# Attention jobs of two heads: row halves for the scores, column halves for the second products

### What is the reference?

```python
def attend(q, k, v):
    s = einsum('...qd,...kd->...qk', q, k)        # scaled
    return einsum('...qk,...kd->...qd', softmax(s), v)
# layer 0: context queries see the 256 context keys, latent queries all 512
o_c, o_l = mixer_ab(h_c, h_l, ...)
...
# layer 1, latent queries only
s_n = einsum('bhqd,bhqnd->bhqn', qblk, kg) + rpb_flat[:, rb]   # neighbours, with bias
s_c = einsum('bhqd,bhcd->bhqc', qblk, k_c)                     # context keys
p = softmax(concatenate([s_n, s_c], -1))
o = einsum(p[..., :nk], vg) + einsum(p[..., nk:], v_c)
```

### What does the change do?

A job takes two heads (`attend_pair`). Queries and keys of heads 64 wide lie packed in the row halves of one tile, without zeros, and the two score matmuls contract over 64 rows each. The second products have the values as weights (64 columns) and the transposed probabilities as the moving side, each head into its column half of one bank, so the output is transposed already. The inverse sums are spread over rows by two more matmuls, copied by ScalarE and multiplied in by VectorE. Row buffers and their transposes are gone. Banks are split: four for scores, two for transposes, two for sums. Products follow the transposes one round later instead of two. In the neighbourhood stage the bias buffer is given back right after the last addition instead of after the job's end, and the share of transposed copies on VectorE goes from none to a quarter.

```diff
+    def attend_pair(self, w, q, k, values, nk, bias, first, dst, done, deps, biased=()):
+
+
+        kt = nk // P
+        scores = [w["scores"].next() for _ in range(2)]
+        of = [b.t[:, 0:nk] for b in scores]
+
+        @self.block.tensor
+        def _(pe):
+            for due in self.due(pe, *deps, *[m for b in scores for m in b.free]):
+                pe.wait_ge(*due)
+            for i in range(2):
+                ins = pe.matmul(of[i], q[i], k[i], start=True, stop=True)
+            self.ma = self.pe.mark(ins.then_inc(self.pe.sem, 1))
+        ready = self.ma
+        yield
+        st, probs = w["stat"].next(), [w["prob"].next() for _ in range(2)]
+        st.free, stfree = [], st.free
+        exps = []
+        for i in range(2):
+            @self.block.vector
+            def _(v):
+                for due in self.due(v, ready, *stfree, *deps, *biased):
+                    v.wait_ge(*due)
+                if bias is not None:
+                    for due in self.due(v, self.dve.mark(v.tensor_tensor(of[i][:, first:nk], of[i][:, first:nk], bias[i], ALU.add)
+                                                         .then_inc(self.dve.sem, 1))):
+                        v.wait_ge(*due)
+                self.ma = self.dve.mark(v.tensor_reduce(st.t[:, i:i + 1], of[i], AX.X, ALU.max, negate=True)
+                                        .then_inc(self.dve.sem, 1))
+            top = self.ma
+
+            @self.block.scalar
+            def _(act):
+                for due in self.due(act, top, *probs[i].free):
+                    act.wait_ge(*due)
+                self.ma = self.act.mark(act.activation(probs[i].t[:, 0:nk], of[i], ACT.Exp, bias=st.t[:, i:i + 1],
+                                                       accum_out=st.t[:, 2 + i:3 + i]).then_inc(self.act.sem, 1))
+            exps.append(self.ma)
+            scores[i].free = exps[i:i + 1]
+        yield
+        yield
+        pts, copied = [w["probT"].next() for _ in range(2)], []
+        for i in range(2):
+            b = w["turned"].next()
+
+            @self.block.tensor
+            def _(pe):
+                for due in self.due(pe, exps[i], *b.free):
+                    pe.wait_ge(*due)
+                for c in range(kt):
+                    ins = pe.transpose(b.t[:, c * P:(c + 1) * P], probs[i].t[:, c * P:(c + 1) * P], self.ident)
+                self.ma = self.pe.mark(ins.then_inc(self.pe.sem, 1))
+            probs[i].free = [self.ma]
+            w["turns"] += 1
+            copied.append(self.copy(0 if w["turns"] % w["share"] == 0 else 1, pts[i].t[:, 0:nk], b.t[:, 0:nk], self.ma, *pts[i].free))
+            b.free = copied[i:i + 1]
+
+        @self.block.vector
+        def _(v):
+            for due in self.due(v, exps[1]):
+                v.wait_ge(*due)
+            self.ma = self.dve.mark(v.reciprocal(st.t[:, 4:6], st.t[:, 2:4]).then_inc(self.dve.sem, 1))
+        inverse = self.ma
+        yield
+        b3, spread = w["summed"].next(), w["spread"].next()
+
+        @self.block.tensor
+        def _(pe):
+            for due in self.due(pe, inverse, *copied, *b3.free):
+                pe.wait_ge(*due)
+            for i in range(2):
+                pe.matmul(b3.t[HD2 * i:HD2 * (i + 1), P:2 * P], st.t[:, 4 + i:5 + i].broadcast_to([P, HD2]), self.ident,
+                          start=True, stop=True)
+            for c in range(kt):
+                for i in range(2):
+                    ins = pe.matmul(b3.t[HD2 * i:HD2 * (i + 1), 0:P], values[c][i], pts[i].t[:, c * P:(c + 1) * P],
+                                    start=(c == 0), stop=(c == kt - 1))
+            self.ma = self.pe.mark(ins.then_inc(self.pe.sem, 1))
+        st.free, summed = [self.ma], self.ma
+        for pt in pts:
+            pt.free = [summed]
+        yield
+        sm = self.copy(1, spread.t[:, :], b3.t[:, P:2 * P], summed, *spread.free)
+
+        @self.block.vector
+        def _(v):
+            for due in self.due(v, summed, sm):
+                v.wait_ge(*due)
+            self.ma = self.dve.mark(v.tensor_tensor(dst, b3.t[:, 0:P], spread.t[:, :], ALU.mult).then_inc(self.dve.sem, 1))
+        b3.free = spread.free = [self.ma]
+        done.append(self.ma)
+        yield
+
+    def share_banks(self, w):
+
+
+        bufs = self.banks.bufs
+        w["scores"], w["turned"], w["summed"] = Turn(bufs[0:4]), Turn(bufs[4:6]), Turn(bufs[6:8])
...
-        kbT = K.sb("kbT", [P, KVB, 2, NT2 * P], ctx=ctx)
+        kbT = K.sb("kbT", [P, KVB, NT2 * P], ctx=ctx)
...
-        blank = K.blanked(kbT[:, :, :, :])
...
+        w["prob"] = K.turn(ctx, "prob", 5, [P, 512])
+        w["probT"] = K.turn(ctx, "probT", 4, [P, 512])
+        w["spread"] = K.turn(ctx, "spread", 2, [P, P])
         w["turns"], w["share"] = 0, 2
-        orow = K.turn(ctx, "orow", 2, [P, 4 * VA])
         for b in w["prob"].bufs:
             b.free = [projected]
-        for b in w["probT"].bufs + orow.bufs:
+        for b in w["probT"].bufs + w["spread"].bufs:
             b.free = [(K.pe, K.pe.count), (K.act, K.act.count), (K.dve, K.dve.count)]
+        K.share_banks(w)
         done = {t: [] for t in range(NT2)}
         jobs = []
 
         def grouped_jobs(t):
             nk = 256 if t < 2 else 512
-            rows = HeadRows(K, orow, oT, 4, t, 4, HD2, done[t])
-            for h in range(HB):
-                g = h // (HB // KVB)
-                jobs.append(K.attend(w, qbT[:, h // 2, t * P:(t + 1) * P], kbT[:, g, h % 2, 0:nk],
-                                     [vb[:, i, g, :] for i in range(nk // P)], nk, None, 0, rows, grouped))
+            for j in range(HB // 2):
+                g = 2 * j // (HB // KVB)
+                sides = [slice(64 * i, 64 * i + 64) for i in range(2)]
+                jobs.append(K.attend_pair(w, [qbT[rows, j, t * P:(t + 1) * P] for rows in sides],
+                                          [kbT[rows, g, 0:nk] for rows in sides], [[vb[:, c, g, :]] * 2 for c in range(nk // P)],
+                                          nk, None, 0, oT[:, 4 + j, t * P:(t + 1) * P], done[t], grouped))
 
         def latent_jobs(t):
             nk = 256 if t < 2 else 512
-            rows = HeadRows(K, orow, oT, 0, t, 4, VA, done[t])
-            for h in range(HA):
-                jobs.append(K.attend(w, qaT[:, h, t * P:(t + 1) * P], kaT[:, h, 0:nk],
-                                     [va[:, i, h, :] for i in range(nk // P)], nk, None, 0, rows, latent))
+            for j in range(HA // 2):
+                pair = (2 * j, 2 * j + 1)
+                jobs.append(K.attend_pair(w, [qaT[:, h, t * P:(t + 1) * P] for h in pair], [kaT[:, h, 0:nk] for h in pair],
+                                          [[va[:, c, h, :] for h in pair] for c in range(nk // P)],
+                                          nk, None, 0, oT[:, j, t * P:(t + 1) * P], done[t], latent))
...
-        qT = K.sb("qnT", [P, HC, SEQ], ctx=ctx)
-
-        @block.gpsimd
-        def _(g):
-            for due in K.due(g, *K.settled):
-                g.wait_ge(*due)
-            K.mb = K.pool.mark(g.memset(qT[:, :, :], 0.0).then_inc(K.pool.sem, 1))
-        blank = K.mb
+        qT = K.sb("qnT", [P, HC // 2, SEQ], ctx=ctx)
...
+        w["prob"] = K.turn(ctx, "prob", 6, [P, 512])
+        w["probT"] = Turn([Buf(spare[:, i // 2, 512 * (i % 2):512 * (i % 2 + 1)]) for i in range(4)])
+        w["spread"] = K.turn(ctx, "spread", 2, [P, P])
+        w["turns"], w["share"] = 0, 4
+        for b in w["prob"].bufs + w["probT"].bufs + w["spread"].bufs:
             b.free = [(K.pe, K.pe.count), (K.act, K.act.count), (K.dve, K.dve.count)]
+        K.share_banks(w)
         done = {2 + t: [] for t in range(TT)}
-        rows = [HeadRows(K, orow[t], oT, 0, t, 4, HD2, done[2 + t]) for t in range(TT)]
-
-        def head(h, t):
-            n, i = h // 4, h % 4
-            if t == 0 and i == 0 and n >= 2:
+
+        def pair(j, t):
+            n = j // 2
+            if t == 0 and j % 2 == 0 and n >= 2:
                 add_window(n)
             b, added = fetched[n]
-            yield from K.attend(w, qT[:, h, t * P:(t + 1) * P], kT[:, h // 2, :],
-                                [vn[:, k, h * HD2:(h + 1) * HD2] for k in range(NT2)], 512, b.t[:, i, t, :], SEQ,
-                                rows[t], ready, added)
-            if t == TT - 1 and i == 3:
+            sides = [slice(64 * i, 64 * i + 64) for i in range(2)]
+            job = K.attend_pair(w, [qT[rows, j, t * P:(t + 1) * P] for rows in sides], [kT[rows, j, :] for rows in sides],
+                                [[vn[:, c, (2 * j + i) * HD2:(2 * j + i + 1) * HD2] for i in range(2)] for c in range(NT2)],
+                                512, [b.t[:, 2 * (j % 2) + i, t, :] for i in range(2)], SEQ, oT[:, j, t * P:(t + 1) * P],
+                                done[2 + t], ready, added)
+            next(job)
+            yield
+            next(job)
+            if t == TT - 1 and j % 2 == 1:
                 b.free = [(K.dve, K.dve.count)]
```

(26 more changed lines are left out.)

### What does the profiler show before the change?

One profiled execution on the slowest core, in us unless ns is written; L12 is line 12 of the kernel. 1 busy time (PEld: TensorE's weight loads), 2 busy tenths in 40 slices (PEclk: granted clock), 3 DMA queues, 4 the chain that ended last, 5 costly groups with the idle time before them and its releaser, 6 DMA issues. The chain is left out here.

```text
span 3139.9 us, 34204 instructions
## 1 busy us (share of the span) xinstructions
PE 2900.7 (92%) x14022; PEld 1723.2 (55%) x14022; DVE 1044.5 (33%) x2724; ACT 569.5 (18%) x1272; POOL 205.5 (7%) x369
## 2 busy tenths in 40 slices
PE   7999999999999999999999799999959997898985
PEld 4577647854567647865576455454424564343332
DVE  3444423413443523522464422121131253111112
ACT  1232311101221412102253100000010241000001
POOL 0000230000000000000000000000022020000001
PEclk9999999999999999999999899999979998999998
DMA  5357476343346437342311299999963215999996
GB/s 203 134 168 259 153 222 241 112 147 136 134 141 249 176 110 260 127 164 64 107 55 36 100 415 426 426 426 428 427 255 89 85 50 233 427 429 427 428 427 279
DMA packets 183286, 720.05 MB, mean 229 GB/s; under 512 B 16049, under 2 KB 25233, under 8 KB 158033
## 3 DMA queue, kind: packets, MB, share of 16 engines
q1 hardware_dynamic: 163600, 667.51, 54.3%
q0 software_dynamic: 19232, 50.24, 5.0%
q10 hardware_dynamic: 288, 0.01, 0.0%
HBM read 694.02 MB, written 25.53 MB: 229 GB/s over the span
## 5 line engine op out<-in xcount | busy, mean ns | idle before, releaser
L2429 PE MATMUL bank<-wslot,xgT 128*64 128x512 f32 x1040 | 488.2, 626 | 71.7 <-DMA wslot<-in_moe_w_up 68.3
L2430 PE MATMUL bank<-wslot,xgT 128*64 128x512 f32 x1040 | 488.7, 627 | 0.0
L554 PE MATMUL bank<-h1T,wslot 128*128 128x256 f32 x2176 | 476.4, 381 | 2.3 <-issue 2.2
L554 PEld LDWEIGHTS bank<-h1T,wslot 128*128 128x128 f32 x2176 | 413.1, 191 | 61.8 <-issue 6.0
L2429 PEld LDWEIGHTS bank<-wslot,xgT 128*64 128x64 f32 x1040 | 144.4, 143 | 336.5 <-issue 336.5
L2446 DVE TENSOR_TENSOR hid<-gs,bank 64x512 f32<-64x512 f32 x65 | 67.8, 1043 | 519.2 <-ACT gs L2440 519.2
L2484 PE MATMUL bank<-wslot,aT 128*64 128x512 f32 x1040 | 230.4, 595 | 1.5 <-DVE aT L643 1.5
L2404 PEld LDWEIGHTS bank<-sel,hT 128*128 128x128 f32 x1600 | 186.8, 197 | 39.5 <-issue 25.1
L2404 PE MATMUL bank<-sel,hT 128*128 128x128 f32 x1600 | 193.0, 282 | 14.1 <-DVE sel L2383 14.1
L2430 PEld LDWEIGHTS bank<-wslot,xgT 128*64 128x64 f32 x1040 | 144.4, 143 | 34.3 <-issue 34.3
L2484 PEld LDWEIGHTS bank<-wslot,aT 128*64 128x64 f32 x1040 | 73.0, 137 | 135.0 <-issue 131.3
(11 more groups left out here) (388 smaller groups left out, 3526.3 us busy)
## 6 DMA issues: line engine op xcount, KB each, us to landing
wslot<-in_moe_w_gate SPq DMA_DIRECT2D x65, 2048.0 KB, 16.1
wslot<-in_moe_w_up SPq DMA_DIRECT2D x65, 2048.0 KB, 12.3
wslot<-in_moe_w_down SPq DMA_DIRECT2D x65, 2048.0 KB, 13.2
wslot<-in_w_in SPq DMA_DIRECT2D x36, 2048.0 KB, 8.9
wslot<-in_w_ada SPq DMA_DIRECT2D x24, 2048.0 KB, 8.1
wslot<-in_ffn_w_up SPq DMA_DIRECT2D x20, 2048.0 KB, 9.1
y_rows<-yo POOLq DMA_DIRECT2D x130, 128.0 KB, 7.7
wslot<-in_w_proj_ssd SPq DMA_DIRECT2D x8, 2048.0 KB, 9.3
```

The costliest lines, as they stand in the source:

```text
L554: ins = pe.matmul(b.t[:, 0:width], w[:, k, j * P:(j + 1) * P], xT(k), start=(k == 0), stop=(k == kc - 1))
L2429: pe.matmul(bk.t[other, :], xt.t[:, k, mine], wg[:, k, :], start=(k == 0), stop=(k == KD - 1))
L2430: ins = pe.matmul(bk.t[mine, :], xt.t[:, k, mine], wu[:, k, :], start=(k == 0), stop=(k == KD - 1))
```

### How fast was the old version?

| what | value |
|---|---|
| time, median of 3 (lowest to highest) | 3142.99 us (3139.17 to 3147.56) |
| span of the profiled execution | 3139.9 us |
| PE, PEld, DVE, ACT busy over the span | 92%, 55%, 33%, 18% |
| joint attention, first score to last product | about 1583 to 1690 us; 32 heads over 256 keys, 32 over 512 |
| neighbourhood attention, scores | 2489.4 to 2562.7 us; 32 heads over 512 keys |
| PE waits in 2489 to 2572 us | 5.9 us at L765, in two waits |
| ACT exponential of 512, 256 columns (L728) | 687, 473 ns |
| ACT read of its sum | 195 ns |
| copy of 128x512 (L643 DVE, L637 ACT) | 692, 596 ns |
| bias addition 128x256 (L717 DVE) | 414 ns |

### What was expected?

TensorE bounds both attention stages before the change, the ScalarE and VectorE loop after it. Savings of 13 us (joint), 6 (neighbourhood) and 1 or 2 (set-up), some 21 together, give 3,121 us, within 3,106 to 3,137.

### Did it help?

Run time went down by 0.78%.

| | before | after |
|---|---|---|
| time, median (lowest to highest) | 3141.22 us (3139.17 to 3147.56) | 3118.97 us (3113.35 to 3122.10) |
| ratio, 95% interval | | 0.9922 (0.9910 to 0.9933) |
| span of the profiled execution | 3139.9 us | 3115.2 us |

What follows compares the result with a forecast made beforehand.

Steps and rivals of the forecast that it cites:

- Column and row halves run side by side: Attention matmuls: two half-size products run together, so a grouped pair's scores and all second products fall from 1.7 to 0.86 us.
- Pairs over 256 keys gain nothing: Joint stage: the ScalarE and VectorE loop takes about 2.4 us (before 2.3), so 16 pairs stay near 37 us.
- TensorE needs 2.8 us for a grouped pair and 3.7 for a latent one: Pairs over 512 keys: TensorE's work after the change, 2.8 us also for neighbourhood pairs; latent 96 rows can't pair.
- The chain of ScalarE and VectorE paces every round: Both attention stages: spread copy, multiplication, transposed copy, reductions and exponentials take 3.4 us (joint, 512 keys), 2.4 (256), 3.9 (neighbourhood).
- Joint stage, 13 us saved: Joint stage over 512 keys: 8 grouped pairs at 3.4 and 8 latent at 3.75 take 57 us instead of 70.
- Neighbourhood stage, 6 us saved: Neighbourhood stage: 16 pairs at 3.9 us plus 5 us of window additions take 67 us instead of 73.
- cover for the shorter groups: Neighbourhood stage: the bias fetch starts sooner after its last read, which makes up for shorter groups; no separate saving given.
- Fewer set-up copies, 1 or 2 us: Set-up: fewer copies were to save 1 or 2 us.
- The strongest way to the other side: Both attention stages: loop 0.7 us longer in all 48 rounds and TensorE's clock lowered, 3,155 us; slower was given 0.06.

### Why was the prediction right, and which of its terms were not?

The prediction said 3,121 us, within 3,106 to 3,137, against 3118.97 measured; it had the direction and the size. Its sum (about 21 us: 13 from the joint stage, 6 from the neighbourhood stage, 1 or 2 from set-up copies) is near the 24.7 us between the profiled executions. In part that is luck: the joint stage gave 4.5 us less than its term and the neighbourhood stage 5.8 us more, and the two errors cancel.

**The main cause.** Of the 24.7 us, 20.2 lie in the two attention stages: 8.45 in the joint one and 11.79 in the neighbourhood one. TensorE set the pace of both in the kernel before (busy for all of 1640 to 1660 us, with DMA at 1 GB/s, and in the neighbourhood stage outside two waits), and a pair of heads over 512 keys now costs it less: 4.39 us before (four heads with the transposes of their row buffer took 8.79), 3.32 for a grouped pair (64 wide, scores on row halves) and 3.98 for a latent one (96 wide, scores as before) after. The larger part are the second products on column halves: with them alone back in the old form the 512-key parts of the two stages grew by 16.7 us, some 13 of them at full clock. That kernel took 3144.6 us, 1.0009 of the kernel before (0.9999 to 1.0019), but 12.5 us of its loss lie in the 256-key part, which ran at half clock for some 30 us; where the clock was full again, its rounds were no longer than in the kernel after. The row halves are worth 7.7 us: with the scores over all 128 rows again, the two stages took 104.46 and 72.07 us instead of 100.60 and 68.20. A second cause, apart from TensorE's work, is the earlier return of the bias buffer: put alone on the kernel before, it cut the neighbourhood stage by 5.95 us. Against all this stand 10.2 us of longer emptying, from the last scores of a stage to its output projection. The parts don't add up exactly, since each was taken from or put on another kernel.

**Column and row halves run side by side: right.** It was read from matmuls elsewhere in the kernel, and in the new form the scores of the grouped heads over 512 keys keep TensorE busy for 9.0 us instead of 16.4, their second products for 13.3 instead of 25.2.

**Pairs over 256 keys gain nothing: right.** The part took 35.17 us before and 35.21 after. The reason given, a chain through ScalarE and VectorE, holds for the grouped half of them only: with the copy of the spread sums on VectorE instead of ScalarE these rounds fell from 2.27 to about 2.08 us, while the latent ones stayed at 2.27, which is their matmuls' own sum (0.98 for scores, 0.27 for spread sums, 0.54 for second products, 0.49 for transposes). Four matmuls for the spread sums and the changes of form cost a short pair what the halves save.

**TensorE needs 2.8 us for a grouped pair and 3.7 for a latent one: too low.** It needs 3.32 and 3.98. The matmuls' own times were right; 0.5 and 0.3 us come on top where the form of the tiles changes. With second products in the old form, a latent round has one form throughout and takes 4.45 us for parts of 1.72, 0.11, 1.74 and 0.88. In the kernel after, the same scores take 1.82, the second products 0.97 where eight pieces of 0.107 make 0.86, and the row-half scores of a grouped pair 1.06 where two pieces of 0.43 make 0.86. That it is the change of form and not a wait for VectorE's inverse sums can be read from such a latent round: the inverse sums are ready at 1638.84 us, and the spread sums start at 1639.69. By the Trainium skill (TensorEngine Tiling (Array Packing), Tiling Modes), changing the tiling mode drains TensorE; the traces agree, with 0.1 to 0.2 us at a change and three changes in a grouped round.

**The chain of ScalarE and VectorE paces every round: only partly.** It was reckoned at 3.4 us for a joint pair over 512 keys, and rounds of 3.32 came close for another reason, since TensorE has no wait in them and they didn't move when the copy of the spread sums went to VectorE. In the neighbourhood stage the step was right: 3.50 and 4.16 us alternate, 3.83 on average for the 3.9 foretold. With all transposed copies on ScalarE rounds fell to 3.32 us in the first part of the stage and to 3.56 in the second, and the stage from 68.20 to 63.14 us, so the 0.69 us copy on VectorE and the chain around it were what TensorE waited for.

**Joint stage, 13 us saved: measured 8.5.** The rounds did give 13.2 (from the first to the last score over 512 keys 65.96 us before, 52.72 after). The term left out is the emptying of the pipeline. From the last score to the output projection it took 7.92 us before and 12.67 after: a pair drains in whole rounds, and TensorE waits in each of the last three, here in the timeline of PE of the kernel after:

```profile
1667.11 1.88 PE L773 MATMUL bank<-hT,qaT 96*128 96x512 f32 x4
...
1675.34 0.44 PE L833 MATMUL bank<-const,stat 128*64 128x128 f32 x4 [0.89 <-DVE stat L823]
...
1678.53 0.44 PE L833 MATMUL bank<-const,stat 128*64 128x128 f32 x4 [0.85 <-DVE stat L823]
...
1679.78 20.44 PE L2053 MATMUL bank<-wslot,oT 128*128 128x512 f32 x47
```

**Neighbourhood stage, 6 us saved: measured 11.8.** This term is the one that missed most. First to last score fell by 17.2 us (72.17 to 54.97), and emptying took 5.4 more (7.82 to 13.23). The prediction set 16 rounds of 3.9 us and 5 us of additions of the neighbour window, 67 us, against 73 us, and the 73 end with the last score. Over that same stretch the kernel after takes some 56 us. The sum was too long in two places. The window additions cost about 0.8 us in each of two rounds (4.96 instead of 4.16 us), since VectorE, which takes 2.50 us for each, was idle for part of every round. And only 15 steps from one pair's scores to the next lie in that stretch, the first three of them 6.5 us together. That 67 is close to the 68.20 us of the whole stage is luck: the emptying, which the sum left out, fills the difference. The early return of the bias buffer had no saving of its own in the sum, where it stood as cover for the shorter groups, though TensorE's two waits of 5.9 us stood in the profile. Put alone on the kernel before, it cut the stage from 79.99 to 74.04 us (ratio for the whole kernel 0.9973, 0.9962 to 0.9984).

**Fewer set-up copies, 1 or 2 us: not shown.** The first joint score came 2.37 us sooner and the stretch between the two stages was 1.22 us shorter. With the early return alone, which leaves the set-up as it was, they were 1.61 and 3.02.

**The strongest way to the other side** was 0.7 us more in each round and a lowered clock. The clock did fall at the start of the joint stage, to 0.50 from about 1583 to 1586 us, and came back. The two ways of going wrong are real ones, though: with VectorE's multiplication by the spread sums one round later, rounds grew by 0.7 us (256 keys) and the kernel took 3161.88 us, and with the old second products the clock stood at half for some 30 us.

### What carries over to other kernels?

When two half-size matmuls are packed side by side, count the changes of tile form in a round (here 0.3 to 0.5 us of 3.3 to 4.0) and the extra matmuls that the new layout needs; for short inner loops they ate the whole saving. When work is bundled into larger jobs of a pipeline in lockstep, add the longer emptying at its end (here 4.8 and 5.4 us), and compare a stage before and after over the same two points. And look for a buffer's give-back mark that stands later than its last read: moving it was worth 6 us alone, with no engine doing less.

### What did the runs show of the hardware that was not expected?

TensorE has a cost where matmuls of different tile forms follow each other: 0.1 us from whole-array transposes to row-half scores (1.02 instead of 0.93 between starts), 0.1 from second products on column halves back to whole-array transposes, 0.2 with row-half scores ahead of column halves. The last 0.2 are not due to the column halves: with the old second products the next matmul after row-half scores is on the whole array, and the scores take 1.06 us there too. What part of it is the change, and what is the row halves themselves, was not separated. At a change the first weight load of the new form does not run ahead. The load for the transposes behind column halves starts with its matmul, at 1640.93 us:

```profile
1640.93 0.86 PEld L812 LDWEIGHTS bank<-const,prob 128*128 128x128 f32 x8 [0.17 <-issue]
```

With the old second products, all on the whole array, the same load starts at 1647.09 us and its matmul 0.11 us later.

The granted clock after a short wait was not the same from kernel to kernel. At the start of the joint stage TensorE waits 2.04 us for the first exponentials. In the kernel after its clock was at 0.50 from about 1583 us and full again from about 1586 on; in the one with the old second products, with the same wait ahead of it, it stayed at 0.50 until about 1614 us, while TensorE was busy without a gap. Why it came back so much later is open.

```profile
1582.36 0.98 PE L773 MATMUL bank<-kbT,qbT 64*128 64x256 f32 x4 [2.04 <-ACT prob L797]
```
